# Input loads of a decoder layer issued from two engines' queues instead of one

**Profiler page.** How to read it: one execution, slowest core, us unless ns; L and a number is a source line. 1 busy time by engine, 2 the same in 40 slices (tenths; PEclk the granted TensorE clock), 3 DMA queues, 4 the chain that set the end, 5 groups by cost and what they waited for, 6 DMA issues and landing times.

```text
span 407.1 us, 6955 instructions; the slowest of 8 cores (404.0 to 407.1 us)
## 1 busy us (share of the span) xinstructions
PE 391.3 (96%) x2740; PEld 343.1 (84%) x2740; DVE 267.3 (66%) x539; ACT 159.5 (39%) x257; POOL 49.6 (12%) x106
## 2 busy tenths in 40 slices
PE   5789999999999999999999999999999999999994
PEld 2677888888888888898887888999899999999993
DVE  1579980988457688862448652283789777777775
ACT  5788971533223121131100131422575444444442
POOL 2334747001221111100001200000000000000000
PEclk9999999999999999999999999999999999999999
DMA  7999961900778744589001613999269999999901
GB/s 201 323 337 335 303 222 23 332 8 22 242 231 239 246 131 148 191 251 303 18 2 53 208 52 117 313 312 340 110 190 312 341 337 348 283 331 348 343 14 52
DMA packets 24514, 86.59 MB, mean 213 GB/s; under 512 B 2721, under 2 KB 2849, under 8 KB 24482
## 3 DMA queue, kind: packets, MB, share of 16 engines
q1 hardware_dynamic: 19874, 69.37, 52.7%
q0 software_dynamic: 4608, 16.78, 13.3%
HBM read 85.62 MB, written 0.52 MB: 212 GB/s over the span
## 4 chain that ended last, share of the span: by engine, by line
PE 45%; issue 42%; DMA 3%; DVE 1%; ACT 1%; DVEq 0%; POOLq 0%; POOL 0%
PE ps L1348 20%; PE ps L1385 17%; PE ps L1407 2%; PE ps L1436 2%; DMA raw<-w_q 2%; PE ps L1323 1%; DMA ada_raw<-ada 1%; PE ps L1465 1%; DVE ada_raw L906 1%; PE ps L1453 0%; DVE hT L950 0%; ACT h_f L624 0%; PE ps L1416 0%; ACT hT L630 0%; DVE x_tok L1316 0%
## 5 line engine op out<-in xcount | busy, mean ns | idle before, releaser
L1385 PE MATMUL ps<-w_split,hT 128*128 128x512 f32 x384 | 94.0, 396 | 0.0
L1348 PE MATMUL ps<-hT,w_split 128*128 128x512 f32 x384 | 89.7, 392 | 1.3 <-DVE hT L950 1.3
L1348 PEld LDWEIGHTS ps<-hT,w_split 128*128 128x128 f32 x384 | 71.4, 188 | 17.0 <-DVE hT L950 2.3
L1385 PEld LDWEIGHTS ps<-w_split,hT 128*128 128x128 f32 x384 | 70.3, 188 | 14.0
L1640 PEld LDWEIGHTS ps<-h,ffn_w 128*128 128x128 f32 x672 | 78.4, 190 | 1.5
L1640 PE MATMUL ps<-h,ffn_w 128*128 128x130 f32 x672 | 78.6, 275 | 0.0
L906 DVE SCALAR_TENSOR_TENSOR ada_raw<-ada_raw,cond 128x1024 f32<-128x1024 f32 x32 | 38.4, 1222 | 15.5 <-DMA ada_raw<-ada 15.4
L1650 PE MATMUL ps<-wd_split,act_split 128*128 128x512 f32 x132 | 35.1, 406 | 0.0
L564 POOL DMA_DIRECT2D ada_raw<-ada x32 | 17.2, 537 | 133.4 <-DVE ada_raw L906 133.4
L842 ACT ACTIVATE conv<-ps,vec 128x128 f32<-128x128 f32 x42 | 18.8, 457 | 33.0 <-PE ps L1640 33.0
L1436 PE MATMUL ps<-h_own,raw 128*128 128x130 f32 x256 | 30.6, 276 | 0.2 <-DMA raw<-w_q 0.2
(11 more groups left out here) (181 smaller groups left out, 466.0 us busy)
## 6 DMA issues: line engine op xcount, KB each, us to landing
ffn_w<-w_up SPq DMA_DIRECT2D x44, 512.0 KB, 16.7
ada_raw<-ada POOLq DMA_DIRECT2D x32, 512.0 KB, 5.4
ffn_w<-w_down SPq DMA_DIRECT2D x22, 512.0 KB, 17.8
ada_first<-ada SPq DMA_DIRECT2D x16, 512.0 KB, 9.9
x_sb<-x SPq DMA_DIRECT2D x8, 512.0 KB, 10.9
raw<-w_i SPq DMA_DIRECT2D x8, 512.0 KB, 8.2
raw<-w_q SPq DMA_DIRECT2D x8, 512.0 KB, 4.8
raw<-w_g SPq DMA_DIRECT2D x8, 512.0 KB, 6.9
```

What stands on the lines that cost most here:

```text
L1348: last = pe.matmul(ps[:, 2 * F_BANKS[h] + half, :], w_split[:, s, a, k * P:(k + 1) * P], hT[:, b, k, half * BANK:(half + 1) * BANK], start ...
L1385: last = pe.matmul(ps[:, bank, :], hT[:, a, k, tile * P:(tile + 1) * P], w_split[:, s, b, at_k:at_k + HALF * P], start=(k == 0 and m == 0) ...
```

**Starting point.**

| what | value |
|---|---|
| median of the timed runs | 409.48 us (408.18 to 428.44) |
| the profiled execution's own time | 408.9 us |
| its span on the slowest core, core 7 | 407.1 us (the cores: 404.0 to 407.1) |
| TensorE busy | 391.3 us, 96% |
| VectorE busy | 267.3 us, 66% |
| ScalarE busy | 159.5 us, 39% |
| GpSimd busy | 49.6 us, 12% |
| transfers | 86.59 MB, mean 213 GB/s |
| mean granted TensorE clock, by core | 0.996 to 0.999 |

**Computes.**

```python
cond = jax.nn.silu(c)                                   # (1, 1024)
mod = (cond @ ada_w[i] + ada_b[i])[:, None, :]          # (1, 1, 6144)
sh1, sc1, g1, sh2, sc2, g2 = jnp.split(mod, N_MOD, axis=-1)
h = rmsnorm(x, pre_mix_g[i]) * (1.0 + sc1) + sh1
y = hgrn2_mixer(h, hgrn_w_in[j], lb_all[i], hgrn_gnorm_g[j], hgrn_w_out[j])   # first: h @ w_in
x = x + g1 * rmsnorm(y, post_mix_g[i])
h = rmsnorm(x, pre_ffn_g[i]) * (1.0 + sc2) + sh2
y = conv_ffn(h, ffn_w_up[i], ffn_dw_w[i], ffn_dw_b[i], ffn_w_down[i])
x = x + g2 * rmsnorm(y, post_ffn_g[i])
```

**Patch.** The row of c, x tiles 1, 3, 5 and 7 and the vectors are issued by ScalarE, ahead of its first square; x tiles 0, 2, 4 and 6 stay with SyncE, as do all weights. Semaphores, buffers and all arithmetic are as they were. The vectors now stand behind tile 3 in ScalarE's order.

```diff
@@ SyncE
-            sp.dma_start(c_row, c).then_inc(c_in, 16)
-            for i in range(NT):
+            for i in range(0, NT, 2):
                 load_x(i)
-                if i == NT // 2 - 1:
-                    sp.dma_start(vec[:, :], vecs).then_inc(vec_in, 16)
@@ ScalarE
+            sa.dma_start(c_row, c).then_inc(c_in, 16)
+            for i in range(1, NT, 2):
+                sa.dma_start(x_sb[:, i, :], x[i]).then_inc(x_in[i], 16)
+                if i == NT // 2 - 1:
+                    sa.dma_start(vec[:, :], vecs).then_inc(vec_in, 16)
             square_x(0)
             sa.wait_ge(c_spread, 1)
             sa.activation(cond[:, :], pair(0), ACT.Sigmoid).then_inc(c_sig, 1)
```

**Effect.** The edit hardly moved the run time (+0.39%).

| | before | changed |
|---|---|---|
| median of all executions, in the comparison of the two | 408.3 us | 410.11 us |
| ratio, 95% interval | | 1.0039 [1.0024, 1.0054] |
| profiled execution's own time | 408.9 us | 409.72 us |
| its span, slowest core | 407.1 us | 407.9 us |
| its span, mean of eight cores | 405.5 us | 407.4 us |

The kernel is slower by 0.39%, about 1.6 us (1.0 to 2.2). That is within 2%, but clear of the noise, and it is not the way that was forecast. Executions in which the cores of one die ran at a lower clock are left out of every ratio and of the medians in the table of experiments, but not of the two medians above. The profiled execution alone shows 0.8 us, since one core (7) was late in the kernel before; the mean over the cores moved by 1.9 us.

What follows compares the result with a forecast made beforehand. TensorE's gapless run from 34.98 us was taken to make only its start matter, with DMA the bound for the weights. Terms -1.3 + 0.5, about -0.8 us of 409.48, gave 408.6 us, range 406.4 to 411.5.

Steps and rivals of the forecast that it cites:

- the change stays within 2%: Whole kernel: time within 2% of before, chance 0.95, against 0.02 for faster and 0.03 for slower by over 2%.
- the sign: Whole kernel: about 0.8 us faster than 409.48 us, too little to be seen beside the spread of the runs.
- the queues are full, and an earlier request brings nothing by itself: DMA from 10 us on, share 0.99 to 1.02: ada rows asked for some 3 us earlier gain nothing by that.
- Half of 2.60 us back: ScalarE's wait for the third x tile, 2.60 us until 11.73: half of it, 1.3 us, is taken back.
- Room in the first 10 us: DMA at share 0.77 and 200 GB/s: two queues reaching 0.9 would bring about 1.3 us of transfer forward.
- ScalarE's added work: ScalarE's start: six issues, 2.6 us, table load of 1.28 us beside them; first square near 4.7 to 5.1, loss 0 to 0.5 us.
- 0.44 us for an issue: SyncE's time per issue before the change, used for ScalarE's six issues: 6 x 0.44 = 2.6 us.
- most of this delay is absorbed later: ScalarE's later first square: 0 to 0.5 us of loss, most of it absorbed by the wait for the third tile.
- The rival: SyncE's ada rows take bandwidth from odd x tiles, each square waits, TensorE's split 4 us late: 413.5 us; no separate chance given.

**Why the prediction was wrong: it priced what moved forward, not what was pushed back.**

The forecast was 0.8 us faster than 409.48 us, in a range of 406.4 to 411.5 us; measured were 1.6 us slower (ratio 1.0039, 1.0024 to 1.0054), 410.11 us against 408.3 for the kernel before in the same comparison. That the change stays within 2% held, and the time lies in the range; the sign did not hold.

**The main cause.** x tile 5, now issued by ScalarE, landed about 2 us later, because its queue shared the DMA engines with SyncE's, in which ada rows, first used at 22.6 us or later on every core, had already followed the four even tiles. The sixth square, which needs that tile, waited 1.84 us on the mean of the cores where it had waited 0.04, VectorE's scaling of the tile started at 20.44 us instead of 18.55, and TensorE's first product moved from 26.98 to 29.01 us. Shown from three sides: putting one ada row (and tile 6) ahead of tile 5 with everything on SyncE's queue cost as much as the change (ratio 1.0055, 1.0035 to 1.0075; two rows cost 1.0119); giving tiles 5 and 7 back to SyncE brought the first product back to 27.53 us and the ratio to 1.0018 (1.0006 to 1.0029); and with every tile left where the change puts it, holding the ada rows until tile 5 or tile 3 had landed cut the wait to 0.23 us.

**The step that failed** is "the queues are full, and an earlier request brings nothing by itself": the sum has no term for what SyncE's earlier requests, asked for some 3 us sooner, do to the tiles in the other queue, and that term was the largest, 2.0 us at the first product. The share of the engines was indeed full (0.99 to 1.02 from 10 us on), and with full engines the earlier requests brought no more bytes in all, but they took their share from the tiles that were waiting. From 12 to 18 us the two queues moved 1.12 and 0.77 MB; the one queue of before had moved 1.96 MB, in the order of need.

**The gain was sized on one core.** "Half of 2.60 us back" rested on the wait for the third x tile on core 7, the slowest. That wait went, and the third square started 0.94 us earlier there. But over eight cores the wait before the change was 0.65 us on the mean, and the third square started at 10.39 before and 10.49 after: no gain. Core 7 was a late core in that execution: its span of 407.1 us lies 1.1 us above that of the next one.

**Room in the first 10 us.** It was there, and little came of it: on core 7 the bytes up to 10 us rose from 2.0 MB (185 and 214 GB/s for 5 us each) to 2.15 (153 and 277), about 0.5 us of transfer, against 1.3 forecast.

**ScalarE's added work.** The six issues were put at 2.6 us, with the first square at 4.7 to 5.1; they took 4.0 us on core 7 (0.81 to 4.81, the vectors alone 1.11; 2.9 to 4.1 us over the cores), and the table load, taken to run beside them, followed them, so the square started at 6.15 (mean of the cores 5.75 against 5.26 before). The Trainium skill says of this, in "ScalarE: Activation LUTs", section "Step-by-step: what each stage is for", that a needed table load is placed right before the instruction that needs it; the trace agrees, 4.85 us against 0.82, with the square at its end. The prediction's 0.44 us for an issue was that of SyncE's first four tiles; its next four took 0.58 each on core 7. That most of this delay is absorbed later was right: with the issue time alone added, the sixth square stood at 16.08 us against 16.07, and the time rose 0.6 us (0.1 to 1.1).

**The rival** in the prediction was the mechanism that happened, ada rows taking bandwidth from odd tiles. It was given as an outside case at 4 us and "each square waits"; it happened, at 2 us, and only one square waited long. It could have been seen before: SyncE's order was the priority list, and two queues of 2.1 MB of tiles, one starting later and carrying the vectors too, end at different times, with ada behind the one that ends first.

**What stays open.** After tiles 5 and 7 are back, 0.55 us remains at the first product. Beside it stand a wait of 1.03 us for tile 1 and one of 1.39 us of VectorE for the vectors (1.54 under the change, none before; neither the prediction nor a trial looked at them); which of the two it comes from was not tried. And holding the ada rows until tile 5 had landed restored the square (wait 0.23 us) but not the time (1.0033): the DMA engines then stood nearly idle from 17 to 19 us, and the first weights came up to 3.6 us late; holding them only until tile 3 had landed brought the first product to 27.87 us, with only two times, 408.75 and 409.15 us, and so no interval.

**What to carry to other kernels.**

Where transfers fill the DMA engines, as here, one queue in order of need acts as a priority list; splitting it gave the less urgent tail of one queue an equal share of packets beside the urgent part of the other. So compare the bytes ahead of each needed tile in each queue before splitting. The Trainium skill says in "DMA: Bandwidth & Descriptors", section "Issuing engines are not separate DMA queues", that issuing from several engines only saves the sequencer's time; here the mean rate stayed (326 GB/s before, 315 after, 12 to 18 us on core 7) and the saving was paid for in order. Size a wait on all cores, not on the slowest alone (2.60 us on core 7, 0.65 on the mean), look for every transfer that moves to the later queue, the vectors too, and look at where the issuing engine's own first work, its table load among it, ends up.

**What the runs showed of the hardware that was not expected.**

- A transfer of c, issued at 0.81 us from ScalarE beside SyncE's tiles, was used by TensorE from 3.56 us on (mean of the cores), against 2.46 when it stood first in SyncE's queue. It cost nothing here, since the sigmoid that reads its product started only after a table load that ended later.
- An issue was not of fixed length. ScalarE's six took 3.91 us on core 7 (0.47, 0.85 for two, 1.11, 1.48 for two), 2.9 to 4.1 us over the cores and 0.59 each on the mean; SyncE's ten for c, the tiles and the vectors in the kernel before took 0.56 each on the mean, the first five 0.45.
- The queues shared by packets, not by bytes: from 12 to 18 us, with the small packets of the vectors in it (113 of 512 B to 2 KB, against 15 in the six microseconds before), ScalarE's queue moved 0.77 MB in 306 packets and SyncE's 1.12 in 308.
- A stretch of 5 us with TensorE busy for 1.00 was followed by 5 us at a mean granted clock of 0.70, which lies between its levels of 1.2 and 2.4 GHz (0.5 and 1.0), and by 1.00 again from 30 us on; it was seen on core 7 where two ada rows stood ahead of tile 5, and the first product was no later for it than the tile was (4.28 and 4.41 us).
